# GpSimd adds six of a block's eight squared tiles before TensorE sums them

### Which function is being tuned?

```python
def rms_norm(x, g):
    y = xf * lax.rsqrt(jnp.mean(xf * xf, axis=-1, keepdims=True) + EPS)
    return (y * g.astype(jnp.float32)).astype(x.dtype)
...
for i in range(DEPTH):                       # DEPTH = 4
    hp = rms_norm(xp, norm_mix_g[i])
    op, ... = pool_sgu_mixer(hp, ...) if i % 2 == 0 else short_conv_mixer(hp, ...)
    xp = xp + op
    kp, vp = memory_kv(mem_prompt, norm_mem_g[i], w_k[i], w_v[i])
    xp = xp + cross_attend(rms_norm(xp, norm_xattn_g[i]), kp, vp, w_q[i], w_o[i])
y_prompt = rms_norm(xp, norm_final_g)
```

### What does the change do?

In the eight norms from the second on, for the four blocks of 512 tokens, GpSimd adds the squared tiles 0 to 5 of a block in 32 bits in `SQA`, part of the state tile `SCX`. It writes the sum back as two bf16 tiles over squares 0 and 1: the rounded sum (high) and the rest (low). TensorE then sums tiles 0, 1, 6 and 7 only. The calls of `add` are put between the loads that GpSimd issues, some of which move; one store queue gets a wait ahead of the load of `SCX`.

```diff
--- before.py
+++ after.py
@@ -197,6 +197,7 @@
         SPT = T2[:, 0:1920].rearrange("p (c s r) -> p c s r", c=8, s=NS)
         NSV = T0[0:16, 1040:2064]
         SCXf = SCX[:].rearrange("p f r s -> p (f r s)")
+        SQA = SCXf[:, 0:512]
         SS, E64, P64 = SCXf[:, 0:128], SCXf[0:64, 128:384], SCXf[0:64, 384:512].bitcast(BF16)
         JK = TT[:, 1, :].bitcast(BF16)[:, 2080:3104].rearrange("p (a b) -> p a b", a=2)
         EE = TB[:, 0, 0:2048].rearrange("p (u k m) -> p u k m", u=2, k=4)
@@ -307,7 +308,10 @@
                     own(b, AC, "ln", nn, bi)
                 GRP["ss", nn, bi] = b
                 pe.wait_ge(*AC.at("sq", nn, bi))
-                for kc in range(8):
+                added = nn and bi < 4
+                if added:
+                    pe.wait_ge(*PO.at("added", nn, bi))
+                for kc in (0, 1, 6, 7) if added else range(8):
                     ins = pe.matmul(PSA[:, b, 0:m], lhsT=onesb[:], rhs=H[:, kc, t0:t0 + m],
                                     start=(kc == 0), stop=(kc == 7))
                 ins.then_inc(*MM.inc("ss", nn, bi))
@@ -1265,6 +1269,24 @@
                     else:
                         pool.dma_start(out=values(n), in_=cv_d[i, k - 16]).then_inc(*KL[n % NKV].inc(n))
 
+            def add(nn, bi, part=(0, 1)):
+
+                t0, n = BLK[bi]
+                hi, lo = H[:, 0, t0:t0 + n], H[:, 1, t0:t0 + n]
+                for fc in ((1, 2, 3), (4, 5))[part[0]] if len(part) == 1 else (1, 2, 3, 4, 5):
+                    pool.wait_ge(*AC.at("sq", nn, bi, fc))
+                    if fc > 1:
+                        pool.wait_ge(*PO.at("add", nn, bi, fc - 1))
+                    elif bi:
+                        pool.wait_ge(*PO.at("added", nn, bi - 1))
+                    pool.tensor_tensor(out=SQA, in0=hi if fc == 1 else SQA, in1=H[:, fc, t0:t0 + n],
+                                       op=ALU.add).then_inc(*PO.inc("add", nn, bi, fc))
+                if 1 in part:
+                    pool.wait_ge(*PO.at("add", nn, bi, 5))
+                    pool.tensor_copy(out=hi, in_=SQA).then_inc(*PO.inc("high", nn, bi))
+                    pool.wait_ge(*PO.at("high", nn, bi))
+                    pool.tensor_tensor(out=lo, in0=SQA, in1=hi, op=ALU.subtract).then_inc(*PO.inc("added", nn, bi))
+
             pool.memset(onesb[:], 1.0).then_inc(*PO.inc("onesb"))
             pool.memset(EPSC[:], EPS).then_inc(*PO.inc("epsc"))
             weights(4)
@@ -1283,16 +1305,34 @@
             ins.then_inc(*PO.inc("wt"))
             for i in range(DEPTH):
                 weights((40 if i % 2 == 0 else 48) - 6)
+                nn, nxt = 2 * i + 1, 2 * i + 2
                 weights(2)
                 cache(i, 0, 6)
-                weights(2)
+                for bi in range(3):
+                    add(nn, bi)
+                weights(1)
+                add(nn, 3)
+                weights(1)
                 cache(i, 6, 16)
                 weights(2)
                 cache(i, 16, 22)
                 weights(2)
-                cache(i, 22, 32)
                 if i + 1 < DEPTH:
-                    weights(6)
+                    weights(2)
+                add(nxt, 0, (0,))
+                cache(i, 22, 26)
+                add(nxt, 0, (1,))
+                cache(i, 26, 28)
+                add(nxt, 1, (0,))
+                cache(i, 28, 31)
+                add(nxt, 1, (1,))
+                cache(i, 31, 32)
+                add(nxt, 2)
+                if i + 1 < DEPTH:
+                    weights(1)
+                add(nxt, 3)
+                if i + 1 < DEPTH:
+                    weights(3)
 
 
         def sync_engine(sp):
@@ -1342,6 +1382,7 @@
                     sp.dma_start(out=nsv_d[j], in_=NSV).then_inc(*STO.inc("nsv", j))
                     memory_store(i)
                 else:
+                    sp.wait_ge(*PO.at("added", 2 * i, 3))
                     sp.dma_start(out=SCX[:], in_=sconvt_d[j]).then_inc(*PL.inc(i))
                     sp.wait_ge(*MM.at("pv", i - 1, 15, 1))
                     memory_load(i)
```

### What does the profiler show before the change?

The page is one execution under the profiler, slowest core; times in us unless marked ns, Lnnn a source line. Parts: engine busy times, 40 slices in busy tenths (PEclk is TensorE's granted clock), DMA queues, the critical chain, the costliest instruction groups (busy, mean ns, idle before and its releaser), DMA issues.

```text
span 2912.3 us, 50244 instructions; the slowest of 8 cores (2906.7 to 2912.3 us)
## 1 busy us (share of the span) xinstructions
PE 2750.3 (94%) x18415; PEld 1577.2 (54%) x18544; DVE 1496.4 (51%) x2570; ACT 952.7 (33%) x2026; POOL 182.1 (6%) x348
## 2 busy tenths in 40 slices
PE   2899899999999999999999999999999999999997
PEld 0455755555555555545545576545555555554553
DVE  1764533556544445464667553354655443545556
ACT  2430322464222022235533132135532211223463
POOL 0000000011000000001000000001000000000110
PEclk9999999999999999999999999999999999999999
DMA  8033155276332421246632315448533431214475
GB/s 203 10 52 63 28 100 91 39 129 121 62 57 51 73 37 30 37 79 110 115 72 33 67 23 92 77 66 133 100 64 63 76 59 31 50 30 75 74 125 152
DMA packets 75803, 214.80 MB, mean 74 GB/s; under 512 B 10064, under 2 KB 24016, under 8 KB 75376
## 3 DMA queue, kind: packets, MB, share of 16 engines
q0 software_dynamic: 48384, 173.04, 36.2%
q1 hardware_dynamic: 27184, 38.55, 4.8%
HBM read 367.05 MB, written 19.62 MB: 133 GB/s over the span
## 4 chain that ended last, share of the span: by engine, by line
PE 91%; DVE 4%; ACT 2%; issue 2%; DMA 1%; DVEq 0%; SPq 0%; ACTq 0%
PE PSA L296 75%; PE PSA L430 3%; PE PSA L311 2%; PE PSA L527 2%; PE PSA L549 2%; DMA XP<-xt 1%; PE PSA L372 1%; PE PSA L538 1%; DVE TT L999 1%; PE PSA L381 1%; PE PSA L561 1%; ACT H L682 1%; PE PSA L575 1%; DVE H L918 1%; PE PSA L454 0%
## 5 line engine op out<-in xcount | busy, mean ns | idle before, releaser
L296 PE MATMUL PSA<-H,WB 128*128 128x416 bf16 (+2 forms) x8660 | 1584.7, 344 | 14.4 <-ACT TT L813 4.4
L296 PEld LDWEIGHTS PSA<-H,WB 128*128 128x128 bf16 x8704 | 850.9, 98 | 710.9 <-issue 25.4
L296 PE MATMUL PSA<-YA,WB 128*128 128x512 bf16 (+2 forms) x3264 | 679.2, 364 | 23.6 <-DVE YA L1031 5.9
L296 PEld LDWEIGHTS PSA<-YA,WB 128*128 128x128 bf16 x3328 | 319.3, 98 | 341.1 <-issue 26.2
L682 ACT ACTIVATE H<-XP 128x512 bf16<-128x512 f32 (+1 forms) x296 | 179.0, 617 | 338.4 <-DVE XP L925 338.4
L925 DVE TENSOR_TENSOR XP<-PSA,XP 128x512 f32<-128x512 f32 x256 | 176.2, 690 | 192.7 <-PE PSA L296 191.4
L1122 DVE TENSOR_TENSOR TT<-PSA,TT 128x416 f32<-128x416 f32 (+1 forms) x160 | 93.8, 588 | 317.1 <-PE PSA L296 315.2
L1246 POOL DMA_DIRECT2D WB<-wst x208 | 111.0, 536 | 2105.2 <-PE PSA L296 1891.5
L918 DVE SCALAR_TENSOR_TENSOR H<-XP,GV,RS 128x512 bf16<-128x512 f32 x256 | 178.2, 749 | 98.1 <-ACT RS L677 98.1
L826 ACT ACTIVATE YA<-PSA 128x416 bf16<-128x416 f32 (+1 forms) x160 | 82.1, 514 | 273.0 <-PE PSA L296 272.9
L813 ACT ACTIVATE TT<-PSA 128x416 f32<-128x416 f32 (+1 forms) x160 | 81.9, 514 | 266.8 <-PE PSA L296 254.2
(11 more groups left out here) (125 smaller groups left out, 1905.2 us busy)
## 6 DMA issues: line engine op xcount, KB each, us to landing
WB<-wst POOLq DMA_DIRECT2D x200, 512.0 KB, 6.1
TT<-ckt POOLq DMA_DIRECT2D x64, 512.0 KB, 11.6
TT<-cv POOLq DMA_DIRECT2D x64, 512.0 KB, 12.3
XP<-xt SPq DMA_DIRECT2D x4, 2048.0 KB, 41.0
yt<-XP SPq DMA_DIRECT2D x4, 2048.0 KB, 8.6
TT<-memt SPq DMA_DIRECT2D x16, 128.0 KB, 8.0
nmk<-TT SPq DMA_DIRECT2D x16, 128.0 KB, 9.5
nmv<-TT SPq DMA_DIRECT2D x16, 128.0 KB, 11.3
```

Of the source, the lines that this page charges most:

```text
L296: ins = pe.matmul(PSA[:, b, 0:m], lhsT=wv[:, kc, col0:col0 + 128], rhs=src[:, kc, t0:t0 + m], start=(kc == 0), stop=(kc == nk - 1))
```

### What were the times without the change?

| | |
|---|---|
| time, median of 3 | 2912.07 us (2910.8 to 2912.25) |
| the profiled execution's own time | 2913.84 us |
| its span on the slowest core | 2912.3 us (all cores 2906.7 to 2912.3) |
| granted TensorE clock, mean of each core | 0.987 to 0.989 |
| TensorE (PE) busy | 2750.3 us, 94% |
| VectorE (DVE) busy | 1496.4 us, 51% |
| ScalarE (ACT) busy | 952.7 us, 33% |
| GpSimd (POOL) busy | 182.1 us, 6% |

### What did the forecast say?

The prediction took TensorE to set the pace where the change acts: 27.7 us of matmuls less 10 for the fourth blocks and 4 for the attention stages, 13 to 14 us saved, giving 2899 us, between 2883 and 2922.

### Faster or slower?

Change in run time: -0.51%.

| | before | with the change |
|---|---|---|
| time, median | 2912.16 us (2910.8 to 2914.58, 4 runs) | 2897.95 us (2895.82 to 2898.58, 4 runs) |
| ratio | | 0.9949, 95% interval 0.9933 to 0.9964 |
| span of the profiled execution, slowest core | 2912.3 us | 2896.6 us |
| TensorE / GpSimd busy | 2750.3 / 182.1 us | 2732.5 / 461.9 us |

Some executions are 2% and more longer, with a lower granted clock on the cores of one die or both, and every time here is the median of the others.

What follows compares the result with a forecast made beforehand.

Steps and rivals of the forecast that it cites:

- 27.7 us if all of it shows: In 32 block sums of eight norms, TensorE setting the pace: 128 matmuls of 0.216 us taken away, 27.7 us.
- Seven GpSimd operations in 7 to 8 us per block, 1.15 us for each with two inputs: GpSimd's additions, copy and subtraction per block: about 1.15 us per two-input operation, at most that for the copy.
- The two engines take turns, so that VectorE's pairs grow by up to 1.15 us: VectorE's normalising pairs of 1.40 us beside GpSimd in the fourth block: each up to 1.15 us longer if they alternate.
- The fourth block comes 1 to 1.5 us late, 8 to 12 us in all: Fourth block of each norm: 1 to 1.5 us later through some turn-taking, 8 to 12 us lost.
- about 3 us of GpSimd work against 4.0 us: Fourth block: last addition, copy and subtraction, about 3 us, have 4.0 us if VectorE and GpSimd don't delay each other.
- GpSimd keeps pace: GpSimd's 7 to 8 us per block fit in the 14 to 15 us that TensorE needs for the block.
- two more output groups: First three blocks: two further output groups stand between the last square and the sum, as slack for GpSimd.
- 3 to 4 us lost in the attention stages, where VectorE is busier: Attention stages: a further 3 to 4 us lost to turn-taking, as VectorE is busier there.
- The strongest rival: Full turn-taking: fourth blocks about 4 us late, 8 x 4 plus 4 x 2 us lost, 2925 us; slower given 0.18.

### Why was the prediction right in its time and wrong in where the loss lay?

The main cause of what was measured: taking away 128 of the sum matmuls is worth 25.9 us by itself (measured with four tiles summed and nothing added on GpSimd: 2885.8 us), and 12.2 us of it are lost again, of which 9.4 us are TensorE's waits for the end of GpSimd's chain (last addition, copy, subtraction). With the same GpSimd work and no such wait the kernel took 2888.6 us; with the wait it took 2897.95 us. The remaining 2.8 us are within the noise of the times; by the traces, VectorE's and ScalarE's own lateness beside the busy GpSimd costs about 3.6 us.

- **"27.7 us if all of it shows", as TensorE sets the pace.** Right: the run with the saving alone showed 25.9 us of it in time, and in its trace each of the 32 sums gives 0.86 us, at a granted clock of 1.00.
- **Seven GpSimd operations in 7 to 8 us per block, 1.15 us for each with two inputs.** Nearly: 8.8 us. An addition takes 1.15 us while VectorE reads a PSUM bank and one SBUF tile, and mostly 1.41 or 1.72 us beside VectorE's normalising, so that the mean is 1.46 us; the copy took 0.61 us, where up to 1.15 us was allowed. The price was partly luck: the selection it was taken from, 1.16 us in the profile before, took 0.63 us in the profile after. The Trainium skill, "GPSIMD Engine Reference", section 3.1, gives about 2.6 cycles per element at 1.2 GHz for a two-input addition; an estimate from that figure is 1.11 us for 512 elements. The trace agrees with its 1.15 us.
- **The two engines take turns, so that VectorE's pairs grow by up to 1.15 us.** Right as a mechanism, and within the bound: pairs of 1.40 us became 1.70 us, and in each mixer's second block the first one 2.32 us. The Trainium skill, "SBUF — State Buffer", section "Who interferes with whom", has a VectorE instruction with two SBUF inputs contend with a GpSimd instruction that reads SBUF, and not one with at most one SBUF input, outside the modes that use both ports. The trace agrees, as the additions beside VectorE's `XP<-PSA,XP` alone stay at 1.16 us.
- **The fourth block comes 1 to 1.5 us late, 8 to 12 us in all.** Right in kind, too large in size: 0.70 us late in five of eight norms, nothing in one and 1.0 and 1.1 us in two, 5.6 us over the eight. The prediction set about 3 us of GpSimd work against 4.0 us. The chain from the sixth square's end to the sum is 0.21 + 1.72 + 0.12 + 0.61 + 0.15 + 1.15 + 0.15 = 4.1 us, and 3.4 us pass from the sixth square's end to the moment when the eighth lets the sum start. The collisions did both: they lengthened the last addition from 1.16 to 1.72 us, and they shortened the 4.0 us to 3.4 us, as they make the sixth square late and not the eighth. Undisturbed, the three operations are 2.9 us, as predicted; the 0.63 us of gaps ahead of and between them and the sum were left out.
- **"GpSimd keeps pace" in the first three blocks of a stretch.** This step failed, for the mixers' second block, whose loss the prediction put at nothing. The sum there starts only once GpSimd has ended, 1.28 us after the eighth square: a stall of 1.74 us by TensorE's starts (eight groups of 1.73 us from 1265.37 end at 1279.18, the sum starts at 1280.92), 7 us over four mixers.

  The slack that was counted, two more output groups (3.5 us of TensorE's time), was never there in a mixer: before the change its sums start only 1.7 to 2.2 us after the eighth square's end, as VectorE and ScalarE come behind TensorE. In the third block GpSimd keeps pace by 0.3 us. In the second VectorE starts its normalising late (it waits 0.96 us for the reciprocal root, before 0.36 us: ScalarE now squares a tile and loads a table of 1.28 us after the shorter sum has ended) and its first pair collides in full, 2.32 us. The late start alone is harmless: with nothing added on GpSimd it is 0.96 us as well, and TensorE doesn't stall.

  Counted from the start of the first block's sum, the sixth square ends at 11.09 us with nothing added and at 12.31 us in the changed kernel, and TensorE is ready for the second sum at 14.68 us. So 1.22 us of the 1.74 us are the sixth square's lateness, and 0.52 us are there because the chain takes 4.11 us where 3.59 us were left. Without the wait for GpSimd 0.66 us of the stall stay, and 1.08 us go. With no additions in that block alone, the four extra matmuls cost less than the stall: from the first addition of the second block to that of the fourth VectorE takes 0.87 us less.
- **3 to 4 us lost in the attention stages, where VectorE is busier.** Wrong: those blocks save 0.80 to 0.86 us of 0.87. The time that TensorE needs for such a block is also longer, 20.1 to 20.7 us against 14.7 to 14.9 us in a mixer, each with nothing added on GpSimd, and the sum stands about 4 us behind the eighth square and 3 us behind the subtraction.

So the predicted 2899 us holds against 2897.95 us because two sizes erred against each other: the fourth blocks and the attentions were charged 14 us and cost about 6, and the mixers' second block was charged nothing and cost 7.

Collision and wait are both needed for most of the loss. An estimate from these rows: with additions of 1.16 us the chain takes 3.55 us, and from an undelayed sixth square (11.09 us) it ends at 14.64 us in a mixer's second block, where TensorE is ready at 14.68 us; in a fourth block it has 4.0 us. No run took the collisions away and kept the wait, so this is argued and not shown.

The strongest rival, a turn-taking so complete that each fourth block comes 4 us late, doesn't happen: VectorE catches up in the last two groups, where it has no normalising to do. From the first to the last addition of a fourth block it takes 14.36 us with GpSimd's additions and without them, and when the sum doesn't wait for GpSimd the way from there to the normalising is only 0.07 us longer than with nothing added.

### What carries over to other kernels?

When work moves to a slow engine, the busy time of that engine says little (GpSimd was 16% busy here); what is paid is the tail from its last input to the consumer, against the tail that was there before. Cut that tail first: adding one square less and rounding once, so that the last operation starts a group earlier, gave 9.7 us with the same number of matmuls on TensorE. It gives up the low part of the sum, and which of the three operations taken away matters most wasn't tried. And look at each block for itself, with the new engine's collisions in it: one block had 0.3 us to spare and its neighbour lacked 1.7 us.

### What did the runs show of the hardware?

A 512-wide addition of GpSimd takes 1.15 us whether both inputs are bf16 or one is 32 bits, a conversion from 32 bits to bf16 0.61 us. Beside VectorE operations that read two SBUF tiles most additions took 1.41 to 1.72 us, and a single VectorE operation up to 1.74 us where it mostly took 0.74 us (before the change the longest was 1.13 us): each is held up by the other, in both directions. In the pair of 2.32 us the addition kept its 1.16 us and VectorE paid. The profile's releaser of a wait for several engines can be the wrong one: here it named ScalarE for 1.57 us, of which GpSimd had caused the larger part, as an unrelated square ended 0.05 us before the sum.
